# Expert rows fetched as pairs of U and V in one gather, worked on one by one, beside four smaller rearrangements

**Trace summary.** How to read it: one execution, slowest core, us unless ns; L and a number is a source line. 1 busy time by engine, 2 the same in 40 slices (tenths; PEclk the granted TensorE clock), 3 DMA queues, 4 the chain that set the end, 5 groups by cost and what they waited for, 6 DMA issues and landing times.

```text
span 658.4 us, 5274 instructions; the slowest of 8 cores (634.1 to 658.4 us)
## 1 busy us (share of the span) xinstructions
PE 480.4 (73%) x1886; PEld 191.9 (29%) x1886; DVE 266.3 (40%) x795; ACT 103.8 (16%) x205; POOL 234.1 (36%) x223
## 2 busy tenths in 40 slices
PE   0869899898946949947694499987869665775436
PEld 0427333364411415211120123324543122321001
DVE  2220531175630786144321430211948367543542
ACT  4120331021311111001000011001204111200001
POOL 2002000004670753617743500000138665477740
PEclk9988889886766766867786699988969896877678
DMA  8999999899799992999999899999977999599993
GB/s 253 343 336 335 343 343 341 311 312 330 244 300 331 321 315 80 284 314 333 322 321 381 230 285 319 351 349 337 352 322 221 325 328 364 170 291 312 335 349 129
DMA packets 36828, 200.21 MB, mean 304 GB/s; under 512 B 4410, under 2 KB 4890, under 8 KB 31042
## 3 DMA queue, kind: packets, MB, share of 16 engines
q0 software_dynamic: 28416, 102.77, 48.1%
q1 hardware_dynamic: 8258, 97.05, 43.3%
q10 hardware_dynamic: 128, 0.05, 0.0%
HBM read 199.54 MB, written 0.31 MB: 304 GB/s over the span
## 4 chain that ended last, share of the span: by engine, by line
PE 36%; DMA 29%; DVE 10%; issue 10%; POOL 10%; ACT 2%; another core or an unknown queue 1%; SPq 1%; DVEq 0%; POOLq 0%; ACTq 0%
DMA GBUF<-peer_v,IDX 11%; PE PS L432 10%; POOL GBUF L391 10%; DMA GBUF<-peer_u,IDX 9%; PE PS L659 7%; DMA RINGB<-weights 5%; PE PS L624 5%; DMA GBUF<-weights 5%; PE PS L589 4%; PE PS L616 2%; PE PS L485 2%; DVE GBUF L1095 1%; DVE TOPU L977 1%; PE PS L408 1%
## 5 line engine op out<-in xcount | busy, mean ns | idle before, releaser
L659 PE MATMUL PS<-GBUF,AREA_D 128*64 128x512 f32 (+1 forms) x416 | 139.3, 807 | 114.5 <-DMA GBUF<-peer_v,IDX 69.2
L391 POOL DMA_INDIRECT GBUF<-peer_u,IDX x104 | 113.9, 1095 | 263.2 <-DVE IDX L1035 211.1
L1095 DVE CUSTOM_DVE_ANT_0 GBUF<-GBUF,AREA_A 128x1024 f32<-128x1024 f32 (+1 forms) x104 | 123.7, 1221 | 117.9 <-DMA GBUF<-peer_u,IDX 84.9
L391 POOL DMA_INDIRECT GBUF<-peer_v,IDX x104 | 111.1, 1068 | 95.9 <-DVE DOT L1095 47.2
L659 PEld LDWEIGHTS PS<-GBUF,AREA_D 128*64 128x64 f32 (+1 forms) x416 | 32.5, 174 | 221.0 <-issue 129.1
L616 PE MATMUL PS<-H,EXPAND 128*128 128x512 f32 x104 | 65.2, 767 | 0.0
L432 PE MATMUL PS<-RINGB,CONDX 128*64 128x512 f32 x256 | 60.7, 624 | 1.0 <-DMA RINGB<-weights 1.0
L794 ACT ACTIVATE AREA_A<-PS 128x512 f32<-128x512 f32 x52 | 30.6, 596 | 176.5 <-PE PS L616 136.9
L624 PE MATMUL PS<-TOP,EXPAND 128*128 128x32 f32 x208 | 37.1, 349 | 11.9 <-issue 9.9
L624 PEld LDWEIGHTS PS<-TOP,EXPAND 128*128 128x128 f32 x208 | 36.1, 273 | 17.3 <-issue 13.1
L432 PE MATMUL PS<-GBUF,CONDX 128*64 128x512 f32 x128 | 33.6, 672 | 3.9 <-DMA GBUF<-weights 3.7
(11 more groups left out here) (171 smaller groups left out, 386.7 us busy)
## 6 DMA issues: line engine op xcount, KB each, us to landing
RINGB<-weights SPq DMA_DIRECT2D x28, 2048.0 KB, 24.6
GBUF<-weights SPq DMA_DIRECT2D x16, 2048.0 KB, 21.1
GBUF<-peer_u,IDX POOLq DMA_INDIRECT x104
GBUF<-peer_v,IDX POOLq DMA_INDIRECT x104
AREA_A<-x_all SPq DMA_DIRECT2D x3, 512.0 KB, 6.5
RINGB<-w_kv SPq DMA_DIRECT2D x1, 1024.0 KB, 34.9
TAB<-table SPq DMA_DIRECT2D x1, 794.0 KB, 9.8
WPOOL<-w_pool SPq DMA_DIRECT2D x1, 256.0 KB, 34.2
```

What stands on the lines that cost most here:

```text
L391: pool.indirect_dma_start(out=GBUF[0:n, i % GATHERS, :], out_offset=None, in_=peer_u if kind == "u" else peer_v, in_offset=bass.IndirectOf ...
L659: ins = T.matmul(half_rows(ACC_BANK, half), WM[0:n, u % 2, e, :], GBUF[0:n, it % GATHERS, HALF * half:HALF * half + HALF], start=u == mine ...
L1095: V.tensor_tensor_reduce(out=rows, in0=rows, in1=XB[0:n, u % XBUFS, :], scale=1.0, scalar=0.0, op0=ALU.mult, op1=ALU.add, accum_out=DOT[0: ...
```

**Starting point.**

- time, 3 runs: 660.68 us (659.28 to 673.33)
- the profiled execution: 660.2 us, span 658.4 us
- PE, DVE, POOL, ACT busy: 480.4, 266.3, 234.1, 103.8 us
- moved by DMA: 200.21 MB, mean 304 GB/s
- mean granted TensorE clock, this core: 0.805
- gathers: 104 of U and 104 of V
- TensorE: V sums (L659), token rows (L616), picks sent (L624) busy: 139.3, 65.2, 37.1 us
- one dot product on DVE (L1095): 1221 ns
- one gather's issue on POOL (L391): 1095 ns (U), 1068 ns (V)

**Computes.**

```python
def peer(h, wq, subkeys, U, V):
    ...
        q = (xb @ wq).reshape(PEER_BLOCK, PEER_HEADS, 2, PEER_DK)
        s = jnp.einsum("nhpk,pek->nhpe", q, subkeys)
        sv, si = lax.top_k(s, PEER_TOPK)
        cand = (sv[:, :, 0, :, None] + sv[:, :, 1, None, :]).reshape(PEER_BLOCK, PEER_HEADS, PEER_TOPK * PEER_TOPK)
        fv, fi = lax.top_k(cand, PEER_TOPK)
        i1 = jnp.take_along_axis(si[:, :, 0], fi // PEER_TOPK, axis=-1)
        i2 = jnp.take_along_axis(si[:, :, 1], fi % PEER_TOPK, axis=-1)
        idx = i1 * PEER_NKEYS + i2
        g = jax.nn.softmax(fv.astype(jnp.float32), axis=-1).astype(xb.dtype)
        act = jax.nn.gelu(jnp.einsum("nhed,nd->nhe", U[idx], xb), approximate=False)
        return jnp.einsum("nhe,nhed->nd", g * act, V[idx])
```

**Modification.** U and V are stored side by side, so one gather of 128 rows of 2048 values brings both, into six slots of 8 KB per partition in place of twelve of 4 KB: 98 gathers in place of 208. The tokens of the two neighbours (first layer) share two gathers of 128 rows. The units are gone: each gather (an item) gets its own dot product, its own gelu, gate and weights (now three dependent instructions on ScalarE), and its own two V sums, and the slot is free after these. The items go part by part, and the top-16 work of the next part is cut into five pieces that stand between the items' dots; the picks are sent by two matmuls in place of 24 or 28, the token rows stay for the whole layer in seven buffers. AREA_A serves as an eighth buffer for weight pieces at times. Outside the mixer, the modulations m0.2, m0.3 and m0.4 are made in four column groups of 256 on 32 partitions each and then spread by four matmuls; keys and queries of attention use all 128 partitions; the constant table comes in two transfers.

```diff
+BOTH = 2 * D
+GATHERS = 6
+HELD = PIECE // BOTH
+SPARE = GATHERS // HELD
...
-UNITS = [(l, b, g) for l in range(LAYERS) for b in range(BLOCKS) for g in range(groups(l))]
-FIRST = 4
+FULL = OWN // GROUP
+GROUPS = FULL + 1
+
+
 ITEMS = []
 for _l in range(LAYERS):
-    _mine = [i for i, u in enumerate(UNITS) if u[0] == _l]
-    ITEMS += [("u", u, half * HH + hh) for hh in range(HH) for u in _mine[:FIRST] for half in range(2)]
-    ITEMS += [("v", u, e) for u in _mine[:FIRST - 1] for e in range(EACH)]
-    _v = FIRST - 1
-    for _i in range(FIRST, len(_mine) + 1):
-        ITEMS += [("u", u, e) for u in _mine[_i:_i + 1] for e in range(EACH)]
-        _to = _i + 1 if _i == groups(_l) - 1 else max(_i, _v)
-        ITEMS += [("v", u, e) for u in _mine[_v:_to] for e in range(EACH)]
-        _v = _to
+    for _j in range(PARTS):
+        if (_l, _j) in ((0, 2), (0, 3)):
+            ITEMS.append((0, 2 * _j - 3, 0, FULL))
+        ITEMS += [(_l, _j, _h, _g) for _g in range(FULL) for _h in range(2)]
+MINE = [[i for i, x in enumerate(ITEMS) if x[0] == _l] for _l in range(LAYERS)]
+LAST0 = MINE[0][-1]
...
+AREA = RING + SPARE
+REFILL = PIECE0["hh"]
+AREA_ITEM = ITEMS.index((0, PARTS - 1, 1, 3))
+IN_AREA = PIECE0["m0.3"] + 1
+OF_RING = PIECE0["gb"] + 1
+PLACED = {IN_AREA: AREA, PIECE0["wq0.0"]: RING + 1, PIECE0["wq0.1"]: RING, PIECE0["wq0.2"]: RING + 2}
...
+PICKS_AT = ((-1, -1, -1, 0, 1), (7, 9, 11, 13, 15), (19, 21, 23, 25, 27))
+SEND_AT = (2, 17, 29)
+ITEMS_AT = (2, 17, 29)
+FOURTH_AT = 5
+ROWS_AT = {1: 4, 3: 5, 5: 6}
+CONV_AT = 44
+BESIDE = [{("m1.0", 0): 6, ("m1.0", 1): 10, ("m1.1", 0): 15, ("m1.1", 1): 19, ("m0.5", 0): 24, ("m0.5", 1): 28,
+           ("m1.2", 0): 47},
+          {("m1.5", 0): 14, ("m1.5", 1): 18}]
+TAKE_AT = [{14: "m1.0", 23: "m1.1", 32: "m0.5"}, {22: "m1.5"}]
...
-            for i, (kind, u, e) in enumerate(ITEMS):
-                l, b, g = UNITS[u]
-                if kind == "u" and g == 0 and e < HH:
-                    pool.wait_ge(sem("indices_made"), PARTS * l + HH * b + e + 1)
+            for i, (l, j, h, g) in enumerate(ITEMS):
+                if g == FULL:
+                    pool.wait_ge(sem("near_made"), j // 2 + 1)
+                elif (g, h) == (0, 0):
+                    pool.wait_ge(sem("indices_made"), PARTS * l + j + 1)
                 if i >= GATHERS:
-
-                    old, v, d = ITEMS[i - GATHERS]
-                    pool.wait_ge(sem("dots_made" if old == "u" else "v_used"), DOTS[old, v, d] if old == "u" else EACH * v + d + 1)
-                first = i - (LAST0 + 1) * l
-                held = [n for n in range(DONE[f"wq{l}.3"]) if BUFFER[n] >= RING and i % GATHERS in spare_rows(BUFFER[n])]
-                if first < GATHERS and held:
+                    pool.wait_ge(sem("v_used"), i - GATHERS + 1)
+                held = [n for n in range(DONE[f"wq{l}.3"]) if RING <= BUFFER[n] < AREA and i % GATHERS in spare_rows(BUFFER[n])]
+                if i - MINE[l][0] < GATHERS and held:
                     pool.wait_ge(ring_used, held[-1] + 1)
-                n = group_rows(l, g)
-                at = EACH * g + e
-                pool.indirect_dma_start(out=GBUF[0:n, i % GATHERS, :], out_offset=None, in_=peer_u if kind == "u" else peer_v,
-                                        in_offset=bass.IndirectOffsetOnAxis(ap=IDX[0:n, b, at:at + 1], axis=0))\
+                rows = NEAR_IDX[:, j // 2:j // 2 + 1] if g == FULL else IDX[:, j, h, g:g + 1]
+                pool.indirect_dma_start(out=GBUF[:, i % GATHERS, :], out_offset=None, in_=peer_uv,
+                                        in_offset=bass.IndirectOffsetOnAxis(ap=rows, axis=0))\
                     .then_inc(gather_in[i % GATHERS], 16)
...
+            def quarter_block(name, v, between={}, pieces=(0, 1)):
+
+                bank = BLOCK_BANK[name]
...
+                for piece in pieces:
+                    n = PIECE0[name] + piece
+                    piece_ready(n)
+                    for kk in range(KH):
+                        k = KH * piece + kk
+                        for q in range(4):
+                            at = kk * D + q * QW
+                            ins = T.matmul(PS[QROWS * q:QROWS * (q + 1), bank, 0:QW], CONDX[:, k, PICK:ROWS],
+                                           piece_buffer(n)[:, at:at + QW], start=False, stop=k == KC - 1,
+                                           tile_position=(0, QROWS * q))
+                        if k in between:
+                            between[k]()
+                    ins.then_inc(ring_used, 1)
+
+            def spread_quarters(name):
+
+                bank = BLOCK_BANK[name]
+                pe.wait_ge(sem("quarters_copied"), QUARTERED.index(name) + 1)
+                for q in range(2):
+                    for half in range(2):
+                        ins = T.matmul(half_rows(bank, half, slice(QW * q, QW * (q + 1))), QUARTER[:, 2 * half + q, :], QUART[:, :],
+                                       start=True, stop=True, tile_position=(0, ROWS * half))
+                ins.then_inc(sem("quarters_spread"), 1)
...
-                def token_rows(u):
+                def token_rows(g):
+
+                    if g or l:
+                        pe.wait_ge(sem("xb_copied"), GROUPS * l + g)
                     for half in range(2):
-                        if 2 * u + half >= 2:
-                            pe.wait_ge(sem("xb_copied"), 2 * u + half - 1)
-                        T.matmul(PS[:, 3 + half, :], rows_of(half, UNITS[u][2]), H[:, :], start=True, stop=True).then_inc(sem("xb_made"), 1)
+                        T0 = ROWS * half
+                        ins = T.matmul(PS[:, 3 + half, :], EXPAND[T0:T0 + ROWS, g * P:g * P + P], H[T0:T0 + ROWS, :],
+                                       start=True, stop=True, tile_position=(T0, 0))
+                    ins.then_inc(sem("xb_made"), 1)
 
                 def send_picks(j):
 
-                    no = PARTS * l + j
-                    pe.wait_ge(sem("picks_made"), no + 1)
-                    for q in range(2 * groups(l)):
-                        g, half = divmod(q, 2)
-                        ins = T.matmul(PS[:, 5 + j % 2, 2 * TOPK * q:2 * TOPK * (q + 1)], rows_of(half, g),
-                                       RI.rearrange("p a b -> p (a b)"), start=True, stop=True)
+                    pe.wait_ge(sem("picks_made"), PARTS * l + j + 1)
+                    for half in range(2):
+                        T0 = ROWS * half
+                        ins = T.matmul(PS[:, 3 + half, 0:2 * TOPK * (GROUPS - l)], SEND[T0:T0 + ROWS, :],
+                                       RIG[T0:T0 + ROWS, 0:GROUPS - l, :].rearrange("p a b -> p (a b)"),
+                                       start=True, stop=True, tile_position=(T0, 0))
                     ins.then_inc(sem("sel_made"), 1)
...
+                queries(0)
+                turn_queries(0)
+                key_scores(0)
+                queries(1)
+                token_rows(0)
+                turn_queries(1)
+                token_rows(1)
+                key_scores(1)
+                token_rows(2)
+                token_rows(3)
+                pe.wait_ge(sem("xb_copied"), GROUPS * l + 4)
+                send_picks(0)
                 queries(2)
-                send_picks(0)
-                token_rows(mine[0])
-                queries(3)
+                turn_queries(2)
                 key_scores(2)
-                send_picks(1)
-                for u in mine[1:XBUFS]:
-                    token_rows(u)
-                key_scores(3)
-                modulation(("m1.0", "m1.5")[l])
-                beside = ({4: "m1.1", 9: "m0.5"}, {})[l]
-                for i, u in enumerate(mine):
-                    if i + XBUFS < len(mine):
-                        token_rows(mine[i + XBUFS])
-                    if l == 0 and i == len(mine) - XBUFS:
-
-                        pe.wait_ge(sem("xb_copied"), 2 * len(mine))
+                for i in mine:
+                    at = i - mine[0]
+                    if at == FOURTH_AT:
+                        queries(3)
+                        turn_queries(3)
+                        key_scores(3)
+                    if at in ROWS_AT and ROWS_AT[at] < GROUPS - l:
+                        pe.wait_ge(sem("sel_used"), PARTS * l + 1 + (at > SEND_AT[0]))
+                        token_rows(ROWS_AT[at])
+                    if at in SEND_AT:
+                        pe.wait_ge(sem("xb_copied"), GROUPS * l + (5 if at == SEND_AT[0] else GROUPS - l))
+                        send_picks(1 + SEND_AT.index(at))
+                    if l == 0 and at == CONV_AT:
+
+                        pe.wait_ge(sem("sel_used"), PARTS)
                         for j in range(2):
                             spread(V_CW + j, 3 + j).then_inc(sem("conv_rows"), 1)
-                        row_bank(V_CW + 2)
-                    n = group_rows(l, UNITS[u][2])
-                    pe.wait_ge(sem("weights_made"), u + 1)
```

(161 more changed lines are left out.)

368 lines of the change are left out of this document (190 added, 178 removed).

**Estimate beforehand.** The prediction took DMA to bound the kernel. From 660.7 us it took 22 us for starved starts, 4 us for smaller dips and 7 us for rate, and added 3 us at the end: 631 us, range 612 to 652 us.

**Outcome.** The kernel now needs 3.0% less time.

The changed kernel takes 641.46 us (median of 10 runs, 640.06 to 645.46), the kernel before 666.7 us on the same chip (median of 10 runs, 659.28 to 679.27). The ratio is 0.970, with a 95% interval of 0.966 to 0.974: 3.0% faster. The predicted 631 us is 10 us too low, inside the range of 612 to 652 us. The ratios here leave out disturbed executions, so they are not exactly the ratios of the medians, and the profiled execution of the kernel before was itself such a one: its cores 0 to 3 took longer than 4 to 7, at a lower granted clock (0.809 against 0.831).

A forecast was written before the change was run, and what follows sets the result against it.

The forecast's parts named there:

- The bound: Whole kernel: DMA bounds it, bytes stay the same, so only filling idle DMA time or a better rate pays.
- the forecast gave nothing for that: TensorE's saved time, some 90 us of token rows and picks, lies beside a full DMA and brings about nothing.
- 22 us of it back: Starts of gathering and of second blocks, both layers: 22 of 27 us of missing DMA come back.
- The rate: Gather queue: rows twice as long close half the distance from 325 to the weights' 340 GB/s, 7 us less.
- 4 us of the remaining smaller dips: Idle DMA outside the five stretches shown: 4 us of these smaller dips come back.
- The end: After the last gather lands: a dot, three ScalarE steps and the sums now follow, about 3 us more.
- The way to the other side: Gathering: six longer-held slots leave too little in flight, 98 items take back 49 us, about 680 us; slower by over 2%: 0.06.

**Why the prediction was right, and where it missed.**

The kernel became 3.0% faster (ratio 0.970, 0.966 to 0.974; 641.46 us), and the forecast was 4.5% (631 us). The direction and the mechanism held. One step, about the rest of the idle time, did not, and the rate gave more than forecast; that the total still came within 10 us is in part luck, as these two misses point opposite ways.

**The bound.** The forecast took DMA as the bound: the same bytes, so time comes only from idle DMA and from the rate. This held. The profiles of the slowest cores have 200.2 and 200.4 MB, 604 and 590 us of busy queues, and 55 and 51 us of idle time. TensorE's busy time fell by 50 us, and the forecast gave nothing for that. Token rows and picks fell from 102 to 25 us, and the V sums rose from 139 to 158 us. That this saving was worth little by itself is supported and not settled: with every V sum done twice, 51 to 57 us more of busy time than in kernels without that on the same chip, the kernel was still 2.7% faster than the kernel before, and 0 to 18 us slower than the changed one. The changed kernel was not run on the chip of the experiments, and the two ends of that span are the comparison by ratios to the kernel before and by plain times. The Trainium skill's "HBM Reference", section Specifications (TRN2), has two cores share one memory domain, which leaves about 358 GB/s for each. The trace agrees as far as it goes: the faster of the two large queues, that of the weights, ran at 340 GB/s before and 345 GB/s after on the slowest core, with all 8 cores at work, and at no more than 349 GB/s on any core of either kernel.

**The main cause of the gain: indices that come in time, and one gather for two rows.** The five stretches in which the kernel before let DMA starve, at the start of gathering in each layer and of each second block, lacked 27 us on its slowest core; the forecast had 22 us of it back, and 25 us came. When the next part's top-16 work was put into one block as late as possible, with nothing else altered, the kernel became 3.5% slower than the kernel before (ratio 1.035), with 106 us of idle DMA where the changed kernel had 51, and the same busy time. So the pieces placed some items ahead are needed to close these holes; what sending the picks by two matmuls and the eighth weight buffer add was not isolated. The other half is the gather itself: with U and V rows fetched by two gathers again, all else as changed, the whole gain was gone (ratio 1.005 to the kernel before). Both are needed, and the gain is no larger because a new hole took 26 us back.

**Whose 27 us.** The forecast read the holes on one core, the slowest. Cores 4 to 7 lacked only 5 to 8 us in the same five stretches. Their spans were 634 to 645 us before and are 635 to 639 us now, and the slowest core came from 658 down to 642 us. In the mean of the eight cores the idle time even rose, from 39 to 49 us, and the whole gain is 20 us of queue time. So closing the holes brought the slowest core down to the others, and the better rate helped all of them. Why core 0 had longer holes was not isolated; its TensorE clock was the lower one, 0.805 against 0.821 to 0.832 on cores 4 to 7.

**The rate, sized too small.** The forecast closed half of the distance between the gather queue's 325 GB/s and the weights' 340, for 7 us. It rose to 336 GB/s, worth 11 us, and the weights' queue gained 4 us; in the mean of the eight cores the two gained 15 and 4 us. The test with two gathers confirms the rows' length as a cause: 317 us of queue time for 4 KB rows, against 306 to 308 us for 8 KB rows, each the mean of eight cores. It also points at what the forecast had not priced, half as many issues on GpSimd: with 215.8 us of issues instead of 117.3 they were 6% of the chain that ended last, where they had been 1%. What this alone costs was not isolated.

**The step that failed: "4 us of the remaining smaller dips".** The forecast took the rest of the idle time as something that could only shrink. Elsewhere it did, by some 7 us (an estimate: what is left of the profiles' 3 us less idle time after the other terms). But the turn from the first to the second layer, where the kernel before lacked 3 us (a DMA share of 0.91 from 368 to 406 us), got a hole of 29 us (a share of 0.23). The new buffer plan gives two weight pieces in a row the same buffer, and the queue that loads them issues in order: it stood from 368.9 to 401.6 us, and four pieces whose ring buffers came free earlier stood behind the one that waited. With that one piece sent to a ring buffer the hole was gone, and the kernel took 0.928 of the time of the kernel before, where the changed kernel takes 0.970: 28 us less, give or take 7, or 11 us less by the plain times, with 16 us less idle DMA in the mean of the cores. That is as much as the 10 us by which the forecast missed, or more. It could have been read from the code, as the plan is a short function whose result can be listed. The Trainium skill's "DMA: Bandwidth & Descriptors", section Anatomy of one DMA, says that DMA engines wait on no semaphore, and that the sequencer waits before it dispatches. The trace agrees: the 33 us stand on SyncE's queue, while DMA moved 34 and 35 GB/s in 375 to 405 us.

**The end.** Forecast 3 us longer, since the last rows now need a dot, three ScalarE steps and the sums. It is 11.5 us from landing to end where it was 8.2 us: 3.3 us.

**The way to the other side** was that six slots of both rows leave too little in flight, as each is held through all the steps of an item. It did not come true: in 285 to 345 us the DMA share is 0.99. With the sums doubled, and so each slot held longer, it is 0.99 there too, and falls to 0.79 and 0.87 only in two stretches in which TensorE is busy throughout.

Not isolated: the modulations in four column groups, the attention on 128 partitions and the split table. DMA was full beside them in both kernels (a share of 0.98 to 1.01 from 15 to 120 us), so there was nothing for them to fill.

**What to carry to other kernels.**

When DMA is the bound, write the idle DMA of each stretch beside what the change gives it, and list the buffer plan of the new kernel as well: in a queue that issues in order, one piece with a late buffer holds up all that come behind it, however many buffers are free. Put the work that makes the next block's indices between the items of this block, far enough ahead; between an early and the latest place lay 43 us here by the ratios, though it is the same work. And fetch what is used together in one gather: rows of 8 KB and half the issues were worth 23 us by the ratios, the whole gain of this change. Read the holes on every core and not only on the slowest: what one core lacks, the others may not, and then the gain ends where the slowest core meets them.

**What the runs showed of the hardware that was not expected.**

TensorE's granted clock in the gather stretches rose when it was given more to do. In 285 to 345 us it was 0.60 with 974 ns for one V sum, between waits for the weights that ScalarE makes, and on another chip of the same kind 0.54 with 1037 ns. With the sums doubled, on that other chip, it was 0.91 with 664 ns, and twice the matmuls cost 5 us more in 60 us. In 300 to 330 us of the changed kernel the clock was 0.50, the lower level of 1.2 GHz, while TensorE was busy for 9.5 and 9.7 us of each 15. So the busy time that a profile shows for matmuls in such a DMA-bound stretch overstates what more of them would cost.

The gather queue moved rows of 8 KB at 333 to 336 GB/s (the changed kernel and the three experiments that keep its gather, each in the mean of eight cores) and rows of 4 KB at 320 and 324 GB/s (the kernel before and the one with two gathers), the same bytes, 128 rows chosen by index at a time.
